# Order of the output matmuls of a gated-DeltaNet chunk, and one clearing of each PSUM bank

**Trace summary.** One profiled execution on the slowest core, in us unless ns is written; L12 is line 12 of the kernel. 1 busy time (PEld: TensorE's weight loads), 2 busy tenths in 40 slices (PEclk: granted clock), 3 DMA queues, 4 the chain that ended last, 5 costly groups with the idle time before them and its releaser, 6 DMA issues.

```text
span 5707.2 us, 104018 instructions
## 1 busy us (share of the span) xinstructions
PE 5526.0 (97%) x42652; PEld 5442.0 (95%) x42652; DVE 2060.1 (36%) x3017; ACT 737.9 (13%) x1559; POOL 2792.9 (49%) x1576
## 2 busy tenths in 40 slices
PE   8999999999999887999999999999999999999998
PEld 7999999999999787999999999999999999999997
DVE  6943332222520399684332222222222222222223
ACT  3410000011100100684000000000000000000000
POOL 3544334344555343434555555555555555555553
PEclk9999999999999898999999999999999999999999
DMA  3332222223342212455332222222222222222222
GB/s 105 94 93 71 76 68 81 88 91 114 117 154 97 77 63 67 136 172 177 123 110 101 91 99 90 91 101 90 98 92 93 98 90 90 102 90 99 90 94 82
DMA packets 229458, 564.52 MB, mean 99 GB/s; under 512 B 53520, under 2 KB 102928, under 8 KB 224016
## 3 DMA queue, kind: packets, MB, share of 16 engines
q1 hardware_dynamic: 229136, 559.46, 29.4%
HBM read 488.65 MB, written 70.74 MB: 98 GB/s over the span
## 4 chain that ended last, share of the span: by engine, by line
PE 86%; DVE 5%; issue 2%; ACT 0%; DMA 0%; POOL 0%; DVEq 0%; SPq 0%; ACTq 0%; POOLq 0%
PE ps L1497 79%; PE aux L1778 2%; PE aux L1614 2%; PE aux L1517 1%; PE aux L1684 1%; PE aux L1683 0%; DVE sel L1372 0%; DVE ti L1328 0%; DVE mrall L1329 0%; DVE ti L1336 0%; DVE oa L1397 0%; DVE xl L961 0%; DVE tv L1325 0%; DVE sel L1347 0%; DVE posu L1353 0%
## 5 line engine op out<-in xcount | busy, mean ns | idle before, releaser
L1497 PE MATMUL ps<-xh,wh 128*128 128x288 f32 x7968 | 2400.3, 301 | 41.1 <-DVE xl L961 37.2
L1497 PE MATMUL ps<-xl,wh 128*128 128x288 f32 x7968 | 2358.7, 296 | 0.0
L1497 PE MATMUL ps<-xh,wl 128*128 128x288 f32 x7968 | 2349.7, 295 | 4.6 <-issue 4.6
L569 POOL CAST wh<-wr 128x1024 fp32r<-128x1024 f32 x786 | 836.1, 1064 | 2809.4 <-PE ps L1497 1640.2
L571 POOL TENSOR_TENSOR wl<-wr,wh 128x1024 fp32r<-128x1024 f32 x786 | 1956.7, 2489 | 63.0
L1497 PEld LDWEIGHTS ps<-xh,wh 128*128 128x128 f32 x7968 | 1502.3, 189 | 66.8 <-issue 43.7
L1497 PEld LDWEIGHTS ps<-xh,wl 128*128 128x128 f32 x7968 | 1508.1, 189 | 0.0
L1497 PEld LDWEIGHTS ps<-xl,wh 128*128 128x128 f32 x7968 | 1505.3, 189 | 1.8
L1497 PE MATMUL ps<-yh,wh 128*128 128x288 f32 x4608 | 1368.2, 297 | 4.7 <-DVE yl L1427 4.7
L1497 PE MATMUL ps<-yl,wh 128*128 128x288 f32 x4608 | 1360.6, 295 | 0.0
L1497 PE MATMUL ps<-yh,wl 128*128 128x288 f32 x4608 | 1356.0, 294 | 0.0
(11 more groups left out here) (232 smaller groups left out, 2507.7 us busy)
## 6 DMA issues: line engine op xcount, KB each, us to landing
wr<-in_w SPq DMA_DIRECT2D x786, 512.0 KB, 3.3
gates_s<-gbuf SPq DMA_DIRECT2D x12, 3072.0 KB, 12.0
gtile<-gates_s SPq DMA_DIRECT2D x32, 1152.0 KB, 5.7
qkv<-qkv_s SPq DMA_DIRECT2D x9, 768.0 KB, 5.2
hid_s<-gl SPq DMA_DIRECT2D x20, 288.0 KB, 11.9
gl<-hid_s SPq DMA_DIRECT2D x20, 288.0 KB, 4.0
mg<-in_x SPq DMA_DIRECT2D x4, 1152.0 KB, 9.3
qkv_s<-lo SPq DMA_DIRECT2D x16, 288.0 KB, 3.0
```

Source lines behind the costliest of these rows:

```text
L569: pool.tensor_copy(wh[u][:, :, :], wr[u][:, :, :]).then_inc(S["hi_done"], 1)
L1497: mm_ = pe.matmul(ps[slot][:, half, 0:HT], a[w][:, t, :], b[:, k, cols], start=first and t == tiles_[0] and x == 0, stop=last and t == til ...
```

**Timings so far.**

- median of 3 runs: 5714.03 us (5710.3 to 5715.08)
- profiled execution, its own time: 5709.0 us
- profiled execution, span: 5707.2 us
- TensorE matmul busy: 5526.0 us, 97%
- TensorE weight loads busy: 5442.0 us, 95%
- GpSimd busy: 2792.9 us, 49%
- VectorE busy: 2060.1 us, 36%
- ScalarE busy: 737.9 us, 13%
- mean granted TensorE clock: 0.982
- chain that ended last, by engine: PE 86%, DVE 5%, issue 2%
- chain that ended last, by line: L1497 79%, L1778 2%, L1614 2%, L1517 1%, L1684 1%, L1683 under 1%

**Task.**

```python
def step(s, xs):
    qk_i, qg_i, kd_i, u_i, w_i, gl_i = xs
    v_new = u_i - jnp.einsum('bhcd,bhde->bhce', w_i, s)
    o_i = jnp.einsum('bhcd,bhde->bhce', qg_i, s) + jnp.einsum('bhij,bhje->bhie', qk_i, v_new)
    s = s * jnp.exp(gl_i)[..., None, None] + jnp.einsum('bhcd,bhce->bhde', kd_i, v_new)
    return s, o_i
```

**Modification.** All eight products with the state come first, then all eight products with the new values. `start` is set for the first head in each of the two banks alone, and `stop` for the last two heads alone. Operands, regions and the number of matmuls stay.

```diff
+            out = lambda h: aux[:, h % 2, h // 2 * C:(h // 2 + 1) * C]
             for h in range(H):
-                out = aux[:, h % 2, h // 2 * C:(h // 2 + 1) * C]
-                pe.matmul(out, state[:, h, :], qg[:, h * C:(h + 1) * C], start=True, stop=False)
-                last = pe.matmul(out, wide(vb)(h), mine(att)(h), start=False, stop=True)
+                pe.matmul(out(h), state[:, h, :], qg[:, h * C:(h + 1) * C], start=h < 2, stop=False)
+            for h in range(H):
+                last = pe.matmul(out(h), wide(vb)(h), mine(att)(h), start=False, stop=h >= H - 2)
             last.then_inc(S["o_ps"], 1)
```

**Effect.** New time over old: 0.9909, so faster.

| | before | after |
|---|---|---|
| median | 5714.56 us (4 runs, 5710.3 to 5717.28) | 5662.97 us (4 runs, 5659.1 to 5663.78) |
| ratio, 95% interval | | 0.9909 (0.9893 to 0.9924) |
| profiled execution, its own time | 5709.0 us | 5663.06 us |
| profiled execution, span | 5707.2 us | 5661.3 us |
| TensorE matmul busy | 5526.0 us | 5481.7 us |

The kernel is 51.6 us faster by the medians, and 45.9 us shorter between the two profiled spans. Most of the difference between these two figures comes from the kernel before, whose profiled execution (5709.0 us) was shorter than all four of its timed runs.

What follows compares the result with a forecast made beforehand. The prediction took TensorE to bound the stretch where the change acts. From 5714.0 us it took 19.6 us for gaps and 4 us for the clock, giving 5690 us, range 5676 to 5702 us.

Steps and rivals of the forecast that it cites:

- both terms: Savings predicted over nine chunks: 19.6 us from removed gaps in the outputs, 4 us from fewer clock falls behind them.
- TensorE sets the pace there, so what it saves comes off the end: In the nine-chunk stretch TensorE is busy 962.59 of 980.00 us, so cuts to its sequence should shorten the kernel.
- The gaps come from changing between 128 and 64 rows, 0.145 us each: In the outputs, each change between products contracting 128 and 64 rows was claimed to leave about 0.145 us.
- All 32 weight loads of a chunk's outputs run at 0.11 us, so 2.2 us a chunk are saved: In the outputs, loads 0.11 us apart without gaps; removing 15 x 0.145 = 2.2 us a chunk, 19.6 us over nine.
- The clock gives 4 us: Behind the outputs, denser work may prevent some falls to 1.2 GHz: 4 us, about a quarter of 15 us.
- The other side: the gap belongs to adding to a region already written, 5718 us: In the outputs, gaps follow adding to written PSUM and stay; the clock falls once more, giving about 5718 us.
- the bound for the case that all falls went away, 5679 us: If every clock fall behind the outputs disappeared, the kernel's time would be near 5679 us.

**Why the prediction was wrong.**

The main cause of the outcome is twofold, and the halves are nearly equal. Making all eight products with the state (128 rows contracted) first and all eight with the new values (64 rows) second takes the outputs of a chunk from 5.48 to 2.84 us at full clock, 23.8 us in nine chunks. And with the gaps gone the clock of TensorE no longer falls behind the outputs: in the nine chunks 51.19 us at 1.2 GHz became 3.41 us, worth 22.7 us at the 0.475 us that a microsecond at the lower clock costs in the traces. The prediction was 5690 us (5676 to 5702); 5662.97 us were measured. It had the direction, and it named both mechanisms, but it had both terms too small, the second by far.

- **TensorE sets the pace there, so what it saves comes off the end.** Right. In the profiled executions 46.5 us were saved on TensorE's own sequence and 45.9 us arrived, and the idle time of TensorE went from 181.2 to 179.6 us; no wait for VectorE, ScalarE or the weights took half of it.
- **The gaps come from changing between 128 and 64 rows, 0.145 us each.** Right in cause and price. When the products alternated nearly as before (13 changes), but none added to the region written just before it and the banks were cleared once, the step from product to product stayed at 0.365 us and the time was 5702.89 us. When each product added at once and each head cleared its bank, but all contracted 64 rows (half of each product with the state was left out), the gaps were gone and the time was 5658.62 us. With seven changes in place of one, the six more cost 0.143 us each. The prediction took 15 changes off, where 14 went. The Trainium skill, "TensorEngine Tiling (Array Packing)", section Key Properties, says that changing the tiling mode drains TensorE; the traces agree, with the price of 0.14 us here.
- **All 32 weight loads of a chunk's outputs run at 0.11 us, so 2.2 us a chunk are saved.** Mis-sized: 2.64 us were. Fourteen changes fewer are 14 x 0.145 = 2.0 us. The other 0.6 us are overlap: side by side, products of two heads that contract the upper and the lower 64 partitions run together, 0.97 us for 16 loads. The row taken as the proof of 0.11 us for 64 rows, the state update of the first chunk, was measured while the clock was at 1.2 GHz; at full clock the same sixteen loads take 0.98 us. That halved clock stood in another row that the prediction cites, and the two were not put together. The Trainium skill, "TensorE: Matmul & The Clock Gate", Part 3, says that weight loads overlap matmuls in flight only where the group of rows differs. The loads 7 ns apart, which only products on opposite halves have, fit the overlap; the "only" is not borne out, since loads with all 128 rows start 0.11 us apart while the matmuls before them last 0.27 us or more by their modelled ends.
- **The clock gives 4 us.** This is the step that failed. Before the change the granted clock fell to 1.2 GHz in or right behind the outputs of each of the nine chunks. The prediction priced these falls by the first, 1.7 us, 15 us in all, where they cost some 24 us: five of the other eight chunks had stretches of 6.8 to 10.2 us. Then it took a quarter of that, with no row for the share. Nearly all of it came back, 22.7 us. With the products made two heads at a time (7 changes) falls came at the outputs of four chunks of nine, and with 13 changes in eight. With all outputs made twice over at the close pace there was none, although the small products lasted as long as before. So it is the outputs with gaps that bring the falls, not the length of the stretch. Whether the clock answers to the gap or to the change of rows that makes it is open, since in every run the two came together.
- **The other side: the gap belongs to adding to a region already written, 5718 us.** Refuted. After the change the eight products with the new values still add to regions already written, and their 16 loads take 0.97 us with no gap; nor was there a gap when each added at once and all contracted 64 rows.

Also the bound for the case that all falls went away, 5679 us, was too high, by the same two sizes.

**What to carry to other kernels.**

On TensorE, group products by the number of rows that they contract, and put products on opposite halves of the partitions (here with outputs in different banks) next to each other: count changes of shape, at 0.14 us each here, and not the matmuls. Before a row is used as the price of an instruction, read the granted clock of its stretch. Where the clock falls behind a stretch with gaps, list all its falls in the kernel and price each by its own length, since closing the gaps may bring back nearly all of it, here about as much again as the gaps themselves; the busy share of TensorE, 97% before and after, shows neither.

**What the hardware showed unexpectedly.**

- The granted clock fell in stretches in which TensorE counted as 100% busy. With 15 changes between products of 128 and 64 rows a chunk, 0.365 us from product to product, it fell in all nine chunks; with 13 changes in eight; with 7 in four; with 6.9 us of the same small products at the close pace (3 changes) in none. What exactly the chip weighs was not tried.
- Float32 products with 64 rows on opposite halves overlap fully in their loads: 0.30 us for four loads of two heads, 0.29 us for two loads of one. This held although their outputs lie on the same partitions, in two different banks.
